# Reordering broadcasts, gate work and weight loads around the slots of a decoder layer

### Which function is being tuned?

```python
def decoder_layer(x, c, ...):
    mod = (jax.nn.silu(c) @ w_ada + b_ada)[:, None, :]            # w_ada: 2048 x 12288
    sh1, sc1, gt1, sh2, sc2, gt2 = jnp.split(mod, 6, axis=-1)
    h = rmsnorm(x, g_pre_mix) * (1.0 + sc1) + sh1
    proj = h @ w_in                                               # 2048 x 6160
    q_sb, k_sb, v_sb, q_g, k_g, v_g, r_g, g_low = jnp.split(proj, ...)
    # stick-breaking attention; a sample token also reads 8 cached pages of K and V (8 samples, 64 pages each)
    z = einsum('bhqd,bhkd->bhqk', q, k) * SB_HEAD_DIM ** -0.5 + bias
    log_beta, log_keep = log_sigmoid(z), where(mask, log_sigmoid(-z), 0)
    tail = cumsum(log_keep, reverse=True) - log_keep
    o_sb = rmsnorm(where(mask, exp(log_beta + tail), 0) @ v, g_sb_out)
    # gated linear attention
    log_alpha = log_sigmoid(g_low @ w_gate_up + b_gate) / 16      # the "gates"
    o_g, s_new = gla_chunked(q_g * GLA_DK ** -0.5, k_g, v_g, log_alpha, s0, 64)
    o_g = rmsnorm(o_g, g_gla_out) * silu(r_g)
    x = x + gt1 * rmsnorm(concat([o_sb, o_g]) @ w_out, g_post_mix)
    h = rmsnorm(x, g_pre_ffn) * (1.0 + sc2) + sh2
    f = (silu(h @ w_ffn_gate) * (h @ w_ffn_up)) @ w_ffn_down
    return x + gt2 * rmsnorm(f, g_post_ffn), ...
```

### What does the change do?

No arithmetic changes. The broadcast of the last sample's query goes from slots 59 and 60 to 61 and 62, and from PSUM bank 4 to bank 5, which the value rows of the samples use until `qlo_ready` is 3; the wait on all 16 broadcasts leaves `dec_products`. Pieces of `w_ada` (18 to 31, and most of 35 to 47) are issued one slot later. The gate work of slots 6 to 15 moves one slot ahead. On VectorE the taking over of the states (`dec_take`) and of the modulation rows (`mod_part`) moves behind the page products of its slot. On ScalarE one root (`rs` with 2) goes from the end of slot 91 into slot 92.

```diff
--- before.py
+++ after.py
@@ -255,15 +255,15 @@
         A_SLOT.update({32 + k: s for k, s in enumerate(
             (96, 97, 98, 100, 101, 102, 103, 104, 105, 106, 107, 108, 110, 111, 112, 114))})
 
-        A_LOAD = {n: A_SLOT[ADA_BEFORE[n]] + 3 for n in range(35, 48) if n not in (38, 39)}
+        A_LOAD = {n: A_SLOT[ADA_BEFORE[n]] + 4 for n in range(35, 48) if n not in (38, 39)}
         A_LOAD.update({32: 94, 33: 95, 34: 98, 38: 101, 39: 102, 48: 113, 49: 116, 50: 118, 51: 120, 52: 121})
         A_AT = {s: n for n, s in A_SLOT.items()}
         TURN_AT = {20: 2, 55: 3, 115: 4}
         KP_SLOT = [20 + 2 * n // 3 if n < 18 else 32 + n - 18 if n < 36 else 50 + 2 * (n - 36) // 3 for n in range(TS * PAGES)]
         KP_AT = {s: [n for n in range(TS * PAGES) if KP_SLOT[n] == s] for s in KP_SLOT}
         KP_PLACE = [n % 5 if n % 5 < 4 else 4 if n < 34 else 5 if n < 54 else 6 for n in range(TS * PAGES)]
-        QB_SLOT = [s + h for s in (17, 22, 27, 35, 43, 49, 56, 59) for h in range(2)]
-        QB_BANK = [7] * 12 + [4] * 4
+        QB_SLOT = [s + h for s in (17, 22, 27, 35, 43, 49, 56, 61) for h in range(2)]
+        QB_BANK = [7] * 12 + [4] * 2 + [5] * 2
         QB_AT = {s: i for i, s in enumerate(QB_SLOT)}
         VGT_AT = {41: 0, 42: 1, 48: 2, 53: 3}
         DEC_SLOT = [62 + e for e in range(24)]
@@ -422,7 +422,7 @@
                         ada_load(n)
                     if 16 <= n < 18 and s == 22 + n - 16:
                         ada_load(n)
-                    if 18 <= n < 32 and s == A_SLOT[n - 2] + 3:
+                    if 18 <= n < 32 and s == A_SLOT[n - 2] + 4:
                         ada_load(n)
                     if A_LOAD.get(n) == s:
                         if n in (32, 33):
@@ -868,11 +868,11 @@
                 if st == 5:
                     act.wait_ge(glow_mm, 1)
                     s.activation(GLOW[:, :], ps[0:RANK, 5, 0:T], ACT.Copy).then_inc(glow_ready, 1)
+                if st == 9:
+                    gate_logs()
                 if st == 10:
-                    gate_logs()
-                if st == 11:
                     gate_logs2()
-                if st == 14:
+                if st == 13:
                     act.wait_ge(g_scan, GH * TB)
                     s.activation(ALP[:, :, :], GATE[:, :, TP:T], ACT.Exp, scale=-1.0 / 16).then_inc(alp_ready, 1)
                 if st == 17:
@@ -953,6 +953,7 @@
                 if st == 90:
                     v_tok(0, 4)
                 if st == 92:
+                    rs(rstd[0:64, :], rvar[0:64, :], 2)
                     v_tok(1, 4)
                 if st == 93:
                     sb_result(0, 4)
@@ -983,8 +984,6 @@
                 for n in KP_AT.get(st - 1, ()):
                     if n % 2:
                         page_sums(n)
-                if st == 91:
-                    rs(rstd[0:64, :], rvar[0:64, :], 2)
                 if st % UPC == UPC - 1:
                     evac_frees(st // UPC)
                     for m in range(3 if st // UPC < NIN + NOUT - 1 else 0):
@@ -1418,29 +1417,24 @@
             def slot(st):
                 if 0 < st < NSLOT - 3:
                     lo(st + 3)
-
-                if st - 1 in DEC_AT:
-                    dec_take(DEC_AT[st - 1])
-                if st - 1 in TURN_AT:
-                    mod_part(TURN_AT[st - 1])
                 if st == 0:
                     dve.wait_ge(wg_split, 1)
                     v.tensor_tensor(WGL[:, :, :], WG[:, :, :], WGH[:, :, :].bitcast(F32), ALU.subtract).then_inc(wg_split, 1)
-                if st == 7:
+                if st == 6:
                     for h in range(3):
                         gate(h)
-                if st == 9:
+                if st == 8:
                     gate(3)
-                if st == 12:
+                if st == 11:
                     dve.wait_ge(g_ln, 1)
                     softplus(GU[:, :, :], GE[:, :, :], GL[:, :, :], GATE[:, :, :], GATE[:, :, :], None)
+                if st == 12:
+                    scans()
                 if st == 13:
-                    scans()
-                if st == 14:
                     dve.wait_ge(g_scan, GH * TB)
                     link(v.tensor_copy(TOT[:, :, 1:2], CB[:, :, TP - 1:TP]))
                     link(v.tensor_tensor(TOT[:, :, 0:1], CB[:, :, P - 1:P], CB[:, :, TP - 1:TP], ALU.add))
-                if st == 15:
+                if st == 14:
                     link(v.memset(ATT[:, :, :, :], 0.0))
 
                     v.memset(QHL[:, :].bitcast(F32), 0.0).then_inc(pick_ready, 1)
@@ -1470,6 +1464,8 @@
                     ins.then_inc(qlo_ready, 1)
                 for n in KP_AT.get(st, ()):
                     page_product(n)
+                if st - 1 in TURN_AT:
+                    mod_part(TURN_AT[st - 1])
                 if st == 25:
                     dve.wait_ge(bank_out, 12)
                     v.tensor_scalar(PGQ[:, 0:GH, :], PGQ[:, 0:GH, :], GLA_SCALE, None, ALU.mult).then_inc(alp_ready, 1)
@@ -1496,6 +1492,8 @@
                 if st == 50:
                     dve.wait_ge(bank_out, 24)
                     v.tensor_copy(VSMP[:, :, :], PK[:, :, TP:T]).then_inc(vsmp_ready, 1)
+                if st - 1 in DEC_AT:
+                    dec_take(DEC_AT[st - 1])
                 if st == 70:
                     dec_scores(1)
                 if st == 72:
@@ -1883,6 +1881,8 @@
                     pe.wait_ge(vg_ready, {8: 2, 10: 3}[i])
                 if i == 12:
                     pe.wait_ge(mod_done, 4)
+                if i == 14:
+                    pe.wait_ge(qlo_ready, 3)
                 pick = PICK[0:32 + TS, b:b + 1].to_broadcast([32 + TS, P])
                 cs = slice(half * 512, half * 512 + 512)
                 mm(ps[:, QB_BANK[i], :], pick, QHL[:, cs], start=True, stop=True).then_inc(qb_mm, 1)
@@ -1946,7 +1946,6 @@
                 if e == 0:
                     pe.wait_ge(srow_ready, 3)
                     pe.wait_ge(qlo_ready, 3)
-                    pe.wait_ge(qb_ready, 2 * TS)
                 else:
                     pe.wait_ge(dec_taken, e)
                 if i < 2:
@@ -2090,10 +2089,10 @@
                         ins = products(ps[0:RANK, 5, 0:T], WGH[:, k, :], WGL[:, k, :], H_HI[:, k, :], H_LO[:, k, :],
                                        k == 0, k == KC - 1)
                     ins.then_inc(glow_mm, 1)
-                if st in (6, 8):
+                if st in (5, 7):
                     pe.wait_ge(glow_ready, 1)
                     pe.wait_ge(misc_in, 64)
-                    for h in range(3) if st == 6 else (3,):
+                    for h in range(3) if st == 5 else (3,):
                         if h == 3:
                             pe.wait_ge(gate_out, 1)
                         mm(ps[:, 5 + h % 3, 0:T], WGU[:, h * DK:(h + 1) * DK], GLOW[:, :], start=True, stop=True)\
```

### Where does the old version spend its time?

How to read it: one execution, slowest core, us unless ns; L and a number is a source line. 1 busy time by engine, 2 the same in 40 slices (tenths; PEclk the granted TensorE clock), 3 DMA queues, 4 the chain that set the end, 5 groups by cost and what they waited for, 6 DMA issues and landing times.

```text
span 1512.3 us, 29251 instructions
## 1 busy us (share of the span) xinstructions
PE 1450.6 (96%) x11298; PEld 1281.0 (85%) x11298; DVE 910.5 (60%) x1469; ACT 664.0 (44%) x1280; POOL 96.7 (6%) x189
## 2 busy tenths in 40 slices
PE   7879999998899999998999999999999999999997
PEld 2247787886668787795899999999999999999996
DVE  2243588995777656367656666566666564446445
ACT  1023477676655543336343434434434343343333
POOL 0000311112322200000000000000000000000000
PEclk9879999999999999999999999999999999999999
DMA  9999999999999978987666565566565655555551
GB/s 370 421 346 359 391 388 404 369 340 389 381 379 334 333 261 274 410 297 286 240 179 185 177 181 175 176 187 177 175 183 178 182 180 180 180 180 178 181 168 58
DMA packets 138275, 394.46 MB, mean 261 GB/s; under 512 B 12874, under 2 KB 17137, under 8 KB 125377
## 3 DMA queue, kind: packets, MB, share of 16 engines
q1 hardware_dynamic: 117730, 319.39, 61.6%
q0 software_dynamic: 20464, 74.00, 12.7%
HBM read 382.14 MB, written 11.21 MB: 260 GB/s over the span
## 4 chain that ended last, share of the span: by engine, by line
PE 81%; DMA 9%; DVE 5%; ACT 3%; issue 1%; POOLq 0%; POOL 0%; SPq 0%; ACTq 0%; DVEq 0%
PE ps L1846 23%; PE ps L1847 23%; PE ps L1848 23%; PE ps L1772 5%; DMA ada_s<-in_w_ada 3%; DMA raw<-in_w_in 2%; DMA k_page<-in_cache_k 2%; DMA v_page<-in_cache_v 2%; PE ps L1978 1%; DMA ada_r<-in_w_ada 1%; PE ps L1904 1%; DVE w_lo L1193 1%; PE ps L1823 1%; DVE k_page L1243 1%; ACT k_page L758 1%
## 5 line engine op out<-in xcount | busy, mean ns | idle before, releaser
L1846 PE MATMUL ps<-h_hi,w_hi 128*128 128x264 f32 x2304 | 666.0, 289 | 6.9 <-DVE h_lo L1181 3.6
L1847 PE MATMUL ps<-h_lo,w_hi 128*128 128x264 f32 x2304 | 656.8, 285 | 0.0
L1848 PE MATMUL ps<-h_hi,w_lo 128*128 128x264 f32 x2304 | 656.2, 285 | 0.0
L1703 DVE TENSOR_TENSOR w_lo<-raw,w_hi 128x1024 fp32r<-128x1024 f32 x256 | 309.5, 1213 | 284.2 <-ACT w_hi L996 282.5
L1846 PEld LDWEIGHTS ps<-h_hi,w_hi 128*128 128x128 f32 x2304 | 436.2, 189 | 52.2 <-issue 37.0
L996 ACT ACTIVATE w_hi<-raw 128x1024 fp32r<-128x1024 f32 x264 | 278.4, 1059 | 405.3 <-PE ps L1848 400.1
L1847 PEld LDWEIGHTS ps<-h_lo,w_hi 128*128 128x128 f32 x2304 | 435.7, 189 | 0.1
L1848 PEld LDWEIGHTS ps<-h_hi,w_lo 128*128 128x128 f32 x2304 | 434.5, 189 | 0.0
L1193 DVE TENSOR_TENSOR w_lo<-raw,w_hi 128x1024 fp32r<-128x1024 f32 x136 | 166.1, 1223 | 162.6 <-ACT w_hi L680 155.1
L680 ACT ACTIVATE w_hi<-raw 128x1024 fp32r<-128x1024 f32 x128 | 134.9, 1055 | 193.7 <-PE ps L1848 165.3
L1847 PE MATMUL ps<-act_lo,w_hi 128*128 (+1 forms) x704 | 200.4, 285 | 0.0
(11 more groups left out here) (319 smaller groups left out, 1173.6 us busy)
## 6 DMA issues: line engine op xcount, KB each, us to landing
ada_r<-in_w_ada SPq DMA_DIRECT2D x64, 1024.0 KB, 9.4
raw<-in_w_in SPq DMA_DIRECT2D x96, 512.0 KB, 8.3
raw<-in_w_ffn_gate SPq DMA_DIRECT2D x88, 512.0 KB, 3.6
raw<-in_w_ffn_up SPq DMA_DIRECT2D x88, 512.0 KB, 3.8
raw<-in_w_ffn_down SPq DMA_DIRECT2D x88, 512.0 KB, 3.7
ada_s<-in_w_ada SPq DMA_DIRECT2D x32, 1024.0 KB, 12.7
k_page<-in_cache_k POOLq DMA_DIRECT2D x64, 512.0 KB, 7.8
v_page<-in_cache_v POOLq DMA_DIRECT2D x38, 512.0 KB, 7.9
```

What stands on the lines that cost most here:

```text
L1703: v.tensor_tensor(LO[:, u % 4, :], RAW[:, u % 4, :], HI[:, u % 4, :].bitcast(F32), ALU.subtract)\
L1846: mm(out, w_hi, xh, start=first, stop=False)
L1847: mm(out, w_hi, xl, start=False, stop=False)
L1848: return mm(out, w_lo, xh, start=False, stop=last)
```

### How long did it take before?

| | before |
|---|---|
| median of 3 runs | 1515.62 us (1513.94 to 1515.82) |
| profiled execution, its own time | 1513.94 us |
| span in the trace | 1512.3 us |
| TensorE (PE) busy | 1450.6 us, 96% |
| VectorE (DVE) busy | 910.5 us, 60% |
| ScalarE (ACT) busy | 664.0 us, 44% |
| GpSimd (POOL) busy | 96.7 us, 6% |
| mean granted TensorE clock | 0.984 |
| DMA | 394.46 MB, mean 261 GB/s |

### What happened to the run time?

Slower: a run takes 0.83% more time than it did.

The changed kernel takes 1527.6 us (median of 4 runs, 1525.54 to 1529.53) beside 1515.72 us for the kernel before: slower, ratio 1.0083 (95% interval 1.0067 to 1.0099), about 12 us. The profiled execution took 1527.67 us with a span of 1526.1 us, 13.8 us more than the span before.

What follows compares the result with a forecast made beforehand. The prediction took TensorE to set the end nearly everywhere, losing time where transfers fill the DMA engines. Its terms, 1.6 + 1.5 - 0.5, made about 2.6 us less: 1513.0 us, range 1508.0 to 1517.0.

Steps and rivals of the forecast that it cites:

- a loss of 0.5 us: Later pieces of w_ada, where the DMA share is 0.99: a slot less of lead may add 0.5 us of waits.
- The way to a slower time that the prediction named: w_ada pieces land late in many of 14 slots, 0.5 us each, 7 us, ending near 1520 us; no chance of its own.
- The step that put the gates and the root at zero: Gate work, taking over of states and root: they meet no wait of TensorE that was seen, so zero.
- the clock for the wait that it saw go: Last query broadcast: a clock falling less in a shorter gap, with pages asked for earlier, gives about 1.5 us.
- A new wait of about 3.3 us for the value rows: Last query broadcast, two slots later: TensorE waits some 3.3 us until VectorE has taken the value rows from bank 5.
- The forecast gain of 1.6 us of waiting and 1.5 us of clock and earlier pages: Last query broadcast: 1.6 us stay won of the 4.87 us wait, plus about 1.5 from clock and earlier page requests.
- VectorE's new order: Taking over of the states on VectorE: it meets no wait of TensorE that was seen, so zero.

### Why was the prediction wrong?

The forecast was 1513.0 us, 2.6 us less than before, in a range of 1508 to 1517 us; the kernel takes 1527.6 us, about 12 us more than before. Percentages below have their 95% intervals behind them.

- **The main cause: 1 MB pieces of `w_ada` issued one slot later land late.** Alone, this made the kernel 0.42% (0.25 to 0.59%) slower, about 6.4 us; taken out of the changed kernel, it gave back about 5.5 of the 12 us. The prediction held it for a loss of 0.5 us, by a slot less of lead in exchange for earlier unit weights. That term was mis-sized by more than tenfold. The median time to land (9.4 us on the page of the kernel before) says little about the tight pieces: one of them had 3.65 us to spare in a stretch with full DMA engines (share 1.03), and another fell behind a reload of 2112 KB in the same queue and took 16.62 us instead of 9.4. Four pieces were waited for, with 8.8 us in all instead of 2.2 for three; the other moved pieces were not waited for. The way to a slower time that the prediction named was this one, but as many small waits of 0.5 us and not as four of about 2 us.
- **The step that put the gates and the root at zero, since they met no wait of TensorE, failed.** The kernel before had no wait there, and that was read as room to move. But a task that is moved ahead meets whatever stands before its producer. With the gate work alone one slot earlier the kernel took 0.26% (0.16 to 0.36%) more, about 3.9 us: TensorE waits (1.78 us in the changed kernel, 1.44 us with the gates alone) for a copy that ScalarE reaches only behind a late weight load. With the root of ScalarE (`rs` with 2) alone moved from the end of slot 91 behind the rounding of slot 92 it took 0.19% (0.09 to 0.28%) more, about 2.9 us. VectorE still asked for the root in slot 91, so it stood 5.14 us instead of 1.08, and TensorE waited 2.09 us for what VectorE does next.
- **Some waits cost more than their length.** In the changed kernel the wait of 1.78 us in slot 5 became 3.3 us, and that of 2.69 us in slot 29 became 4.3 us, with a granted clock of 0.93 over slots 5 to 9 and 0.85 over slots 29 and 30, instead of 1.00. The wait of 2.09 us behind the root cost 2.2 us there, at a clock of 1.00. The prediction counted the clock for the wait that it saw go, and not for those that came.
- **The broadcast: the new wait was right, the gain was not.** A new wait of about 3.3 us for the value rows was foreseen; with the broadcast alone moved it was 3.66 us. The forecast gain of 1.6 us of waiting and 1.5 us of clock and earlier pages did not show: that kernel is between 0.02% faster and 0.18% slower. No row of the kernel before gives the 1.5 us. The clock was no better: it fell behind the new wait instead of the old one, and over slots 55 to 74 it was 0.96 before, with the broadcast alone, and in the changed kernel. The waits for pages did shrink, from 9.4 to 6.7 us with the broadcast alone. Where that and the 1.6 us went is open, since one profile of these 20 slots varies by about 2 us without any change there.
- **VectorE's new order** (states and modulation rows taken over behind the page products) was put at zero, and with the broadcast beside it the time is 0.05% slower (0.05% faster to 0.15% slower). That it met no wait was not so: TensorE waited 4.6 us for states and 1.8 us for modulation rows in the changed kernel. The waits for pages fell from 9.4 to 3.2 us in the same stretch; what the order costs without the broadcast was not measured.

The single changes add up to 0.42 + 0.26 + 0.19 + 0.05 = 0.92%, beside 0.83% (0.67 to 0.99%) for the change as a whole.

### What carries over to other kernels?

Before a prefetch is issued later, take from the trace each transfer's time to spare, from its landing to its use, and look at what the new place puts ahead of it in its queue; the median says nothing of the few that are tight. A task without a wait is not free to move: look at what stands before its producer on that engine at the new place, and move both ends of an exchange together. Where transfers fill the stretch, a wait taken away may be worth nothing, as the broadcast's was here (1.0008 with it alone moved), until a timed run shows otherwise.

### What did the runs show of the hardware?

**A wait of TensorE cost its length where the granted clock stayed up, and up to a little over twice that where it fell.** The table sets TensorE's one wait in some slots, where the kernel before had none and a clock of 1.00, beside the time that these slots took over the kernel before. Each row is one execution. What the wait does not account for is close to the share of clock lost, times the length of the slots (for the second row 0.07 of 26.1 us, about 1.8 us).

| slots | kernel | wait, us | granted clock | longer by, us |
|---|---|---|---|---|
| 5 to 9 | only the gates moved | 1.44 | 1.00 | 1.5 |
| 5 to 9 | the whole change | 1.78 | 0.93 | 3.3 |
| 5 to 9 | the whole change without the later pieces | 2.62 | 0.88 | 5.8 |
| 29 and 30 | the whole change | 2.69 | 0.85 | 4.3 |
| 90 to 92 | the whole change | 2.09 | 1.00 | 2.2 |
| 90 to 92 | the whole change without the later pieces | 2.09 | 0.93 | 3.6 |
| 108 to 110 | only the pieces later | 2.71 | 1.00 | 2.8 |
| 108 to 110 | the whole change | 2.27 | 0.89 | 3.8 |

The rows of slots 90 to 92 (stretch, busy us of PE, PEld, DVE, ACT and POOL, clock, DMA share, GB/s), of the whole change and of the change without the later pieces:

```profile
540.04:560.97 20.93, 18.84 (x142) 13.85 (x140) 12.16 (x21) 8.70 (x15) 2.67 (x5) 1.00 0.77 262
```

```profile
541.88:564.26 22.38, 20.29 (x141) 14.99 (x140) 12.17 (x21) 8.71 (x15) 2.68 (x5) 0.93 0.79 275
```

So the length of the wait alone did not decide it: 2.71 us went by at 1.00, and 1.78 us did not. In the changed kernel the granted clock was 0.76 on average from 229 to 236 us, right behind the wait of 2.69 us; the two levels behind such a mean are 1.2 and 2.4 GHz. Where the clock fell, this agrees with the Trainium skill, "TensorE: Matmul & The Clock Gate", section "Part 1: The HAM clock gate (the "warmup" mystery)", which ties the clock to how busy TensorE was just before.
